# Unread products of ones issued on TensorE around the first transposes and behind three sandwich norms

## What was changed

A helper issues products of ones_r (128 by 128, all ones) by itself, repeated four times along the columns, into a bank of PSUM, each one starting its sum anew. It is called with seven products between the transpose of the gains and the first turns, with six behind those turns, and, ahead of the sub-layers at the first, second and third sandwich norm, with ten ahead of the turns and three behind them. The ten stand behind a wait for the evacuation of all blocks but the last of the phase before. Nothing reads what they write.

```diff
--- before.py
+++ after.py
@@ -1254,6 +1254,12 @@
                                           ident[:, :])
                     tr.then_inc(x_turned, 1)
 
+            def keep_busy(n, bank):
+
+                for _ in range(n):
+                    pe.matmul(ps[:, bank, :].rearrange("p (a t) -> p a t", a=TB), ones_r[:, :],
+                              ones_r[:, :].unsqueeze(1).to_broadcast([P, TB, P]), start=True, stop=True)
+
             def turn_rest(t, u):
 
                 if u == 0:
@@ -1276,7 +1282,9 @@
             pe.wait_ge(constants, 8)
             pe.wait_ge(mix_gains_loaded, 16)
             pe.transpose(ps[:, 3, 0:2 * KT], gain_rows[0:2 * KT, :], ident[0:2 * KT, 0:2 * KT]).then_inc(gains_turned, 1)
+            keep_busy(7, 0)
             turn(0, range(0, 4))
+            keep_busy(6, 0)
             pe.wait_ge(gains_ready, 1)
             tokens_out(gate_v, 0, x_parts, x_ready, lambda u: UK * u + UK, t=0)
             pe.wait_ge(spatial_masked, 1)
@@ -1323,7 +1331,10 @@
 
             for layer in range(2):
                 t = 1 + 2 * layer
+                pe.wait_ge(evacuated, UP[layer].block0 - 1)
+                keep_busy(10, 0)
                 turn(t, range(0, 4))
+                keep_busy(3, 0)
                 columns_out(UP[layer], 0, x_parts, x_ready, KT * t, t=t)
                 with pe.Fori(1, FP) as i:
                     columns_out(UP[layer], i, x_parts, x_ready, KT * t)
@@ -1333,7 +1344,10 @@
                 if layer == 1:
                     break
 
+                pe.wait_ge(evacuated, q_in.block0 - 1)
+                keep_busy(10, 0)
                 turn(2, range(0, 4))
+                keep_busy(3, 0)
                 columns_out(q_in, 0, x_parts, x_ready, KT * 2, t=2)
                 with pe.Fori(1, q_in.pairs) as i:
                     columns_out(q_in, i, x_parts, x_ready, KT * 2)
```

## The program it belongs to

```python
for layer in range(DEPTH):                      # 2
    hn = rms_norm(h, pre_mix_g[layer])
    if layer < N_A:                             # layer 0
        mix = chunked_gmlp(hn, ...)             # u * (W_s v + b), then @ w_out
    else:                                       # layer 1
        kvn = rms_norm(h, kv_norm_g)            # k, v = kvn @ w_k, kvn @ w_v
        mix = stick_breaking_attention(hn @ b_w_q, k, v) @ b_w_o
    h = h + rms_norm(mix, post_mix_g[layer])
    f = conv_ffn(rms_norm(h, pre_ffn_g[layer]), ffn_w_up[layer], ..., ffn_w_down[layer])
    h = h + rms_norm(f, post_ffn_g[layer])
```

## The kernel as it stood

| | |
|---|---|
| time, median of 3 runs | 2171.72 us (2171.62 to 2173.23) |
| span of the profiled execution | 2170.2 us |
| TensorE (PE) busy | 2142.6 us, 99% of the span |
| VectorE (DVE) busy | 1434.5 us, 66% |
| ScalarE (ACT) busy | 1015.4 us, 47% |
| chain that ended last | PE 96%, DVE 1%, ACT 1%, issue 1% |
| mean granted TensorE clock | 0.997 |

### Its profile

One profiled execution on the slowest core, in us unless ns is written; L12 is line 12 of the kernel. 1 busy time (PEld: TensorE's weight loads), 2 busy tenths in 40 slices (PEclk: granted clock), 3 DMA queues, 4 the chain that ended last, 5 costly groups with the idle time before them and its releaser, 6 DMA issues.

```text
span 2170.2 us, 32172 instructions
## 1 busy us (share of the span) xinstructions
PE 2142.6 (99%) x11234; PEld 1832.1 (84%) x11234; DVE 1434.5 (66%) x1708; ACT 1015.4 (47%) x1158; POOL 43.9 (2%) x56
## 2 busy tenths in 40 slices
PE   8999999999999999999999999999999999999998
PEld 6888878888888888888788888888888888888887
DVE  5485567878777775444765675567787877774444
ACT  5444454444444444433654574454444444444442
POOL 1030000000000000000000000000000000000000
PEclk9999999999999999999999999999999999999999
DMA  8655546666566666556455544556666666665554
GB/s 269 185 175 174 191 141 202 190 188 191 175 201 190 187 203 199 186 187 209 160 189 189 184 146 165 189 161 194 187 190 183 194 191 186 176 225 194 193 192 152
DMA packets 208226, 406.09 MB, mean 187 GB/s; under 512 B 12496, under 2 KB 12608, under 8 KB 207520
## 3 DMA queue, kind: packets, MB, share of 16 engines
q1 hardware_dynamic: 206784, 398.51, 58.5%
q0 software_dynamic: 1248, 6.67, 0.9%
q10 hardware_dynamic: 128, 0.04, 0.0%
HBM read 403.06 MB, written 2.10 MB: 187 GB/s over the span
## 4 chain that ended last, share of the span: by engine, by line
PE 96%; DVE 1%; ACT 1%; issue 1%; DMA 0%; POOL 0%; DVEq 0%; POOLq 0%; ACTq 0%; SPq 0%
PE ps L1182 37%; PE ps L1185 19%; PE ps L1198 13%; PE ps L1200 12%; PE ps L1199 12%; DVE w_lo L749 1%; PE ps L1253 1%; PE ps L1317 0%; ACT w_hi L441 0%; PE ps L1380 0%; PE ps L1351 0%; ACT x_parts L486 0%; ACT junk L478 0%; DMA h<-in_x 0%; DMA raw<-in_b_w_q 0%
## 5 line engine op out<-in xcount | busy, mean ns | idle before, releaser
L749 DVE TENSOR_TENSOR w_lo<-raw,w_hi 128x1024 fp32r<-128x1024 f32 x752 | 922.9, 1234 | 671.3 <-ACT w_hi L441 666.4
L441 ACT CAST w_hi<-raw 128x1024 fp32r<-128x1024 f32 x752 | 783.8, 1049 | 965.0 <-PE ps L1185 537.7
L1182 PE MATMUL ps<-x_parts,w_hi 128*128 128x512 f32 x3328 | 1161.5, 395 | 4.0 <-issue 2.0
L1185 PE MATMUL ps<-x_parts,w_lo 128*128 128x256 f32 x3328 | 925.2, 278 | 0.0
L1182 PEld LDWEIGHTS ps<-x_parts,w_hi 128*128 128x128 f32 x3328 | 625.7, 188 | 150.9 <-DVE w_lo L749 3.5
L1185 PEld LDWEIGHTS ps<-x_parts,w_lo 128*128 128x128 f32 x3328 | 627.1, 188 | 0.0
L1198 PE MATMUL ps<-w_hi,g_parts 128*128 128x512 f32 x704 | 273.9, 389 | 0.0
L1200 PE MATMUL ps<-w_hi,g_parts 128*128 128x512 f32 x704 | 273.9, 389 | 0.0
L1199 PE MATMUL ps<-w_lo,g_parts 128*128 128x512 f32 x704 | 273.9, 389 | 0.0
L1200 PEld LDWEIGHTS ps<-w_hi,g_parts 128*128 128x128 f32 x704 | 132.1, 188 | 27.7
L1199 PEld LDWEIGHTS ps<-w_lo,g_parts 128*128 128x128 f32 x704 | 132.1, 188 | 27.5
(11 more groups left out here) (147 smaller groups left out, 1505.2 us busy)
## 6 DMA issues: line engine op xcount, KB each, us to landing
raw<-in_ffn_w_up SPq DMA_DIRECT2D x352, 512.0 KB, 3.7
raw<-in_ffn_w_down SPq DMA_DIRECT2D x176, 512.0 KB, 4.3
raw<-in_a_w_in SPq DMA_DIRECT2D x64, 512.0 KB, 4.3
raw<-in_a_w_out SPq DMA_DIRECT2D x32, 512.0 KB, 4.2
raw<-in_b_w_q SPq DMA_DIRECT2D x32, 512.0 KB, 3.6
raw<-in_w_k SPq DMA_DIRECT2D x32, 512.0 KB, 4.1
raw<-in_w_v SPq DMA_DIRECT2D x32, 512.0 KB, 4.1
raw<-in_b_w_o SPq DMA_DIRECT2D x32, 512.0 KB, 4.5
```

Of the source, the lines that this page charges most:

```text
L441: act.copy(w_hi[:, slot, :, :], raw[:, slot, :, :]).then_inc(unit_hi, 1)
L749: dve.tensor_tensor(w_lo[:, slot, :, :], raw[:, slot, :, :], w_hi[:, slot, :, :].bitcast(F32), ALU.subtract).then_inc(unit_split, 1)
L1182: pe.matmul(ps[:, bank + m, :], w_hi[:, slot, kk, m * P:(m + 1) * P], src[:, kt, :, :].rearrange("p a t -> p (a t)"), start=first, stop=False,
L1185: mm = pe.matmul(ps[:, bank + m, 0:T], w_lo[:, slot, kk, m * P:(m + 1) * P], src[:, kt, HI, :], start=False, stop=last, skip_group_check=True)
```

## Measured

About level: a run takes 0.24% less time than it did.

| | before | after |
|---|---|---|
| time, median of 15 runs each | 2173.64 us (2170.64 to 2176.99) | 2168.41 us (2166.87 to 2171.14) |
| ratio | | 0.9976, 95% interval 0.9969 to 0.9983 |
| the profiled execution: span | 2170.2 us | 2168.1 us |
| the profiled execution: own time | not on record | 2170.29 us |
| mean granted clock | 0.997 | 0.999 |

The kernel became faster by 0.24%, 5.2 us between the medians. The two profiled executions differ by only 2.1 us, and why is a part of what follows.

What follows compares the result with a forecast made beforehand. The prediction took TensorE to set the end over nearly the whole span. Savings of 1.8 + 2.2 + 1.8 = 5.8 us, about 0.5 of it lost, gave 2166.4 us, between 2164.8 and 2169.8.

Steps and rivals of the forecast that it cites:

- the start: At the kernel's start: first unit's 12 products take 2.7 us instead of 5.1, less 0.6 us of delay, saving 1.8 us.
- a loss it allowed for: Over the faster stretches: splits and turns late at the faster pace, since ScalarE and VectorE hand over just in time; about 0.5 us.
- The low clock costs 2.2 us at norm 1 and 1.8 us at norm 3: Behind norms 1 and 3: 19 instructions take 5.0 us, not 3.0, plus 0.2 from turns; 15 take 4.2, not 2.4.
- The ten products fit in the wait: Behind a norm: ten products take 2.3 us of the 2.71 us wait; three more, 0.7 us, fit behind turns at high clock.
- If the clock doesn't respond to the products: At start and norms: added products at 0.43 us delay real work, giving 2175.5 us; chance of any slower time 0.04.
- 2171.7 less 5.3: Whole kernel: savings of 5.8 us, about 0.5 of it lost, giving 2166.4 us.

## Review

### Why the prediction was right, and where it missed

The prediction gave 2166.4 us, 2164.8 to 2169.8, faster by over 0.2% as the likeliest; measured were 2168.41 us and 0.9976. The direction and the range held, and so did the mechanism behind the norms. But one term, the start, was too large; a loss it allowed for didn't come, another took its place in the trace, and the level it started from was low. That these misses left the time in the range is in part luck.

The main cause of the measured gain is the clock behind the norms. Before the change TensorE waits about 2.5 to 2.7 us there for the new stream, and the granted clock falls to 0.50, the lower level of 1.2 GHz, for 3.4 or 6.8 us behind some of the three norms: 1 and 3 in one trace, 1 and 2 in the other. With ten products of 512 columns in the wait it stayed at 1.00 in all twelve such places of four traces. The mean granted clock says the same of more executions: 0.999 or 1.000 in all 25 of the changed kernel, 0.994 to 0.998 in all 62 of the kernel before, where even 0.998 stands for at least one low stretch, as the low clock behind TensorE's last product comes to 0.001 at most in the traces. With those behind the norms alone the kernel took 2169.82 us, 0.9981 of before (0.9972 to 0.9990). With all of the products in place, but 16 columns wide instead of 512, it took 2173.77 us, 0.9999 of before (0.9990 to 1.0009), and the clock fell behind all three norms; those products were over after 1.18 us of the wait, and whether they would hold the clock if they lasted through it wasn't tried. The Trainium skill (TensorE: Matmul & The Clock Gate, What's actually happening) says that the throttled state is the default and that activity releases it. The narrow products agree: with little work in the wait the clock was at 0.50 behind it. The same section says that the point of the switch varies from run to run. So it does here: in two traces of the kernel before, TensorE's clock rose at 14.7 and at 14.3 us.

Point by point:

- *The low clock costs 2.2 us at norm 1 and 1.8 us at norm 3.* The traces gave 2.3 and 1.4. Right in mechanism and nearly in size. They were not fixed costs, though. In a second trace of the kernel before, the clock held at norm 3 and fell at norm 2, which cost 1.3 us, and the low stretch at norm 1 was 3.4 us long instead of 6.8 and cost about 0.9. Nor were the two traces typical: they have 10.2 and 6.8 us of low clock behind the norms, while the mean granted clock of the 62 executions, 0.9963, comes to some 11 to 14 us (an estimate: 16 us of low clock, less the 1.7 to 4.5 behind TensorE's last product). The prediction took its terms from a single trace that was milder than the average.
- *The ten products fit in the wait, and the three behind the turns too.* Right: the turns wait 0.42 and 0.24 us for the stream still, and the first unit starts 1.94 us behind the first transpose, as it did before at norm 2, where the clock was high. Whether the three are needed is open. Without them, and without the six at the start, the kernel took 2168.60 us, 0.9981 of before, with the clock at 1.00 behind all three norms in its trace; but the mean granted clock of six of its eleven executions was 0.998, so that there was a low stretch somewhere in each of them.
- *The start gives 1.8 us: 2.4 from a first unit at the high clock, less 0.6 for turns that start late.* This is the term that was mis-sized: it gave 1.2 us in the first trace. The clock rose before the first unit, as was said, at 7.4 us, and that unit became 2.3 us shorter; but it started 1.06 us later than before, not 0.6. The prediction took the time at which the seven products start, 3.45 us, as given, and it was 3.92. They stand behind the transpose of the gains, and the landing of that DMA now decides: with TensorE's first instruction at 3.11, 3.71 and 4.55 us the start was worth 1.7, 1.2 and 0.3 us. Before the change this landing had over 2 us of slack, as TensorE then sat idle for 2.42 us until the stream came. The products at the start alone gave 2175.07 us, 1.0009 of before (0.9999 to 1.0018), so their worth in time is not shown. Why most of its executions took 2173.6 us or more stays open.
- *About 0.5 us is lost to splits and turns that are late at the faster pace.* Not seen. In the trace of the change the lead over the trace before, 3.45 us right behind norm 1, was still 3.42 behind norm 2. What took back time instead was the pace of TensorE in the products for q and k, 115 instructions in 20 us instead of 118 at the same clock, 2.7 us in all.
- *If the clock doesn't respond to the products: 1.5 us lost at the start and 1 us behind each norm, 2175.5 us.* The clock did respond, and the products behind the turns ran 0.23 us apart. The sum was wrong besides: 1.5 and three times 1 on 2171.7 are 2176.2.
- *2171.7 less 5.3.* The difference between the medians was 5.2 us, almost the same, but from 2173.64 and not from 2171.72, the median of only three runs. With runs between 2170.6 and 2177.0 three are too few to fix a level to 2 us. Nor is the agreement of 5.2 with 5.3 proof of the terms, since both medians mix executions of either pace.

The slower pace isn't brought by the change: the same program, profiled a second time, ran the q and k products at 118 instructions in 20 us and took 2165.68 us, and the first profile, at 115, took 2170.29. The times of the changed kernel fall in two groups, 2166.9 to 2168.4 (eight runs) and 2169.7 to 2171.1 (seven), and ten more runs of it in 2165.7 to 2167.2 (four) and 2169.3 to 2170.3 (six); the groups are about 3 us apart, near the 2.7 us that this pace costs. That the groups are the two paces rests on the profiled executions, the only ones in which the pace can be seen. What decides it is open. Of four traces with the clock held at the norms three had the slower pace at q and k, of four without none, so a link isn't excluded either. The slower pace at gate u, 115 instructions in 20 us instead of 117, was in one of the two traces of the kernel before and in one of the two of the changed kernel.

### What to carry to other kernels

Where TensorE bounds the kernel and stands idle for 2.5 us at a hand-over, look at the granted clock behind the wait, in more than one profile, and at its mean over many executions: the cost is not the wait alone but the products at half speed behind it, 0.8 to 2.7 us here. Unread products as wide as the real ones, few enough to be done when the data lands, gave it back here; as many of 16 columns didn't. Put them behind nothing that can be late: those at the start stood behind the landing of a small DMA, and their gain went from 1.7 to 0.3 us with it.

### What the runs showed of the hardware that was not expected

- The same stream of products of 512 and 256 columns, with TensorE busy throughout and a granted clock of 1.00, ran at about 118 or about 115 instructions in 20 us. The pace held over a whole stretch (150 us for q and k, over 40 us for gate u) and differed between executions of one program. In the 720 us behind norm 3 it never differed between the eight traces.
- Waits of the same length were survived or not: in the first trace of the kernel before the clock held through waits of 2.53 and 0.87 us at norm 2, and in the second it was 0.50 behind waits of 2.54 and 0.87 us at the same place.
- Products of 512 columns at the low clock lie 0.43 us apart, at the high one 0.23, a factor of 1.9.
